# Post-norm with the weight product first, a split FFN block preparation, and two FFN slices inside the attention loop's last steps

## What was changed

The post-norm `x + pt * r * g` was (square, root) then `t = (pt * r) * g` then `x = x + t`. Now the second pass is `t = pt * g`, which does not read the root `r`, and the third is `x = t * r + x`. The second pass is ordered behind the square, not behind the root. The square's discarded output goes to another buffer: in the FFN to the PSUM banks of `pp[0]`.

The first mixing tile's residual blocks and the second tile's first blocks get fixed buffers and other load times, and three of the second tile's blocks are prepared inside `out_stage` where there were two. `conv_a(3)` moves in front of `b_unit(2)`. The sixth of the eight `b_mm` units moves from step 1 to the front of the loop. `prep3` is split: square and root at the end of step i (4 to 7), scaling in step i + 1 (5 to 8), transposes at steps 6 to 9. The FFN's first two slices are issued in step 16, ahead of that step's `t_p`, with output buffers of their own, and the order of the slices starts with 4 and 5.

```diff
         def post(pt, bk, xs, g, gkey, store, junk):
             def one():
-                square(pt[:, :], bk, jnk[:, :] if junk else tj[:, :], "jk" if junk else tk, i, ss)
+                jb, jk = junk if junk is not None else (pp[0][:, :], ["bk0", "bk1"])
+                square(pt[:, :], bk, jb, jk, i, ss)
                 finish_rstd(i, ss, r)
             def two():
-                stt(t[:, :], pt[:, :], r, g[:, :], MUL, MUL, bk + ["st%d" % i, gkey], [tk])
+                tt("dve", tm0[:, :], pt[:, :], g[:, :], MUL, bk + [gkey, "sq%d" % i], ["tm0"])
             def three():
-                tt("dve", xt[xs], xt[xs], t[:, :], ADD, [xk, tk], [xk])
+                stt(xt[xs], tm0[:, :], r, xt[xs], MUL, ADD, [xk, "tm0", "st%d" % i], [xk])
...
             cv_unit(t, 3, lambda h: ln_norm(4, 8) if h == 0 else None)
+            conv_a(3)
             b_unit(2)
             n_t(0, 2)
-            conv_a(3)
             b_unit(3)
...
+        XS0 = [21, 0, 1, 2, 4, 9, 5, 6]
+        XN0 = [3, 10, 0, 1, 2, 3, 4, 10]
+        def bf0(b):
+            if b == 0:
+                lres(4)
+                lres(5)
+                lnext(1)
+            if b == 1:
+                lres(6)
+                lres(7)
         def ex0(b):
-            if b in (0, 2, 5, 6):
-                i = {0: 0, 2: 1, 5: 2, 6: 3}[b]
-                xn[i] = load_x(x_d[8 + i])
+            if b in (4, 5, 6):
+                lnext(b - 2)
+            if b in (2, 4, 6):
+                pn1(b // 2 - 1)
             if b in (3, 5, 7):
-                pn1((b - 3) // 2)
-            if b in (4, 6):
-                pn2((b - 4) // 2)
+                pn2(b // 2 - 1)
             if b in (6, 7):
                 t_x(b - 6, hp[b - 6], "act")
...
-        b_mm(0, 5)
+        b_mm(0, 6)
...
+        def prep31(i):
+            k, ss, r = rstd(128)
+            square(xt[x3[i]], ["x%d" % x3[i]], jnk[:, :], ["jk"], k, ss)
+            finish_rstd(k, ss, r)
+            return k, r
+        def prep32(i, tok):
+            s = hsc[0] % hslots[0]
+            hsc[0] += 1
+            return prep2((s,) + tok, xt[x3[i]], "x%d" % x3[i], G2, "G2")
...
+            if i >= 3:
+                po[i - 3][0]()
             if 1 <= i <= NB:
                 sc_norm(i - 1)
             if i >= 3:
-                po[i - 3][0]()
-            if i >= 3:
                 po[i - 3][1]()
...
             if i == 1:
-                b_mm(5, 8)
+                b_mm(6, 8)
+            if i == NB:
+                for k in range(2):
+                    ffn_slice(0, GORD[k], sgx[k][:, :], "sgx%d" % k)
...
+            if 5 <= i < 9:
+                h3p[i - 5] = prep32(i - 5, h3r[i - 5])
             if 2 <= i < NB + 2:
                 po[i - 2] = attn_out(i - 2, xa[i - 2])
-            if i in (4, 6, 7, 8):
-                k = {4: 0, 6: 1, 7: 2, 8: 3}[i]
-                x3[k] = xa[k]
-                h3p[k] = prep3(k)
-            if i in (5, 7, 8, 9):
-                k = {5: 0, 7: 1, 8: 2, 9: 3}[i]
-                t_3(k, h3p[k], "act")
+            if 4 <= i < 8:
+                x3[i - 4] = xa[i - 4]
+                h3r[i - 4] = prep31(i - 4)
+            if 6 <= i < 10:
+                t_3(i - 6, h3p[i - 6], "act")
...
         def final_post(pt, bk, xs, B):
             for h in range(2):
-                act(tmt[0][1][:, h * 512:(h + 1) * 512], pt[:, h * 512:(h + 1) * 512], AF.Square, [bk[h]], ...)
+                act(pp[0][:, hs[h]], pt[:, hs[h]], AF.Square, [bk[h]], ...)
+                tt("dve", tm0[:, hs[h]], pt[:, hs[h]], G4[:, hs[h]], MUL, ...)
             (root on GpSimd, as before)
             for h in range(2):
-                stt(tm0[:, hsl], pt[:, hsl], r, G4[:, hsl], MUL, MUL, ...)
-                tt("dve", xt[xs][:, hsl], xt[xs][:, hsl], tm0[:, hsl], ADD, ...)
+                stt(xt[xs][:, hs[h]], tm0[:, hs[h]], r, xt[xs][:, hs[h]], MUL, ADD, ...)
                 out_toks.append(dma("sp", "xsf%d" % h, out_d[ORD[B]][:, hs[h]], ...))
```

More of the change, by code:

```diff
@@ L292, in build_program @@
         xw = buf([128, 2, D], F32, Z0 + 8192, ["x12", "x13"])
-        xq = buf([128, D], F32, Z0 + 18432, ["x5"])
+        xq = buf([128, 2, D], F32, Z0 + 16640, ["x5", "x6"])
+        sgx = [buf([128, FT], F32, Z0 + 6144, ["sgx0"]), buf([128, FT], F32, Z0 + 34816, ["sgx1"])]
+        x21 = buf([128, D], F32, U0 + 34816, ["x21"])
         hT = gbuf([128, 8, TT], BF16, U0, ["h%d" % b for b in range(8)], "hT")
@@ L329, in build_program @@
         assert SB_BASE + o <= SB_END, o
-        xt = ([xr[:, i, :] for i in range(4)] + [x4[:, :], xq[:, :], None, None, None] + [xv[:, i, :] for i in range(2)]
+        xt = ([xr[:, i, :] for i in range(4)] + [x4[:, :], xq[:, 0, :], xq[:, 1, :], None, None] + [xv[:, i, :] for i in range(2)]
               + [xg[:, :]] + [xw[:, i, :] for i in range(2)] + [xu[:, i, :] for i in range(4)]
-              + [xy[:, i, :] for i in range(3)])
+              + [xy[:, i, :] for i in range(3)] + [x21[:, :]])
         jnk = buf([128, D], BF16, U0 + 32768, ["jk"])
-        tmt = [(tm0, sbt([128, D], BF16, C0 + 16384)), (tmp1, sbt([128, D], BF16, U0 + 26624))]
+        jn0 = sbt([128, D], BF16, U0 + 26624)
         hst = [hsC[:, 0, :], hsC[:, 1, :], hs2[:, :]]
@@ L404, in square @@
         def square(src, srckeys, junk, junkkey, i, ss):
-            act(junk, src, AF.Square, srckeys, [junkkey, "st%d" % i], scale=1.0 / 32.0, accum_out=ss)
+            act(junk, src, AF.Square, srckeys, list(junkkey) + ["st%d" % i, "sq%d" % i], scale=1.0 / 32.0, accum_out=ss)
         hsc = [0]
@@ L413, in prep1 @@
             hsc[0] += 1
-            square(xap, [xkey], hst[s][0:n, :], "hs%d" % s, i, ss)
+            square(xap, [xkey], hst[s][0:n, :], ["hs%d" % s], i, ss)
             finish_rstd(i, ss, r, n)
@@ L443, in t8 @@
             copy_on(eng, dst, pv[:, 0:8 * n].rearrange("p (k n) -> p k n", n=n), [bk], dkeys)
-        tmc = [0]
-        tset = [[0, 1]]
         pend = []
@@ L452, in flush, with post @@
                 pend.pop(0)()
-        def post(pt, bk, xs, g, gkey, store, junk=False):
+        def post(pt, bk, xs, g, gkey, store, junk):
             i, ss, r = rstd(128)
[L456 to L459, removed]
+            xk = "x%d" % xs
             def one():
-                square(pt[:, :], bk, jnk[:, :] if junk else tj[:, :], "jk" if junk else tk, i, ss)
+                jb, jk = junk if junk is not None else (pp[0][:, :], ["bk0", "bk1"])
+                square(pt[:, :], bk, jb, jk, i, ss)
                 finish_rstd(i, ss, r)
             def two():
-                stt(t[:, :], pt[:, :], r, g[:, :], MUL, MUL, bk + ["st%d" % i, gkey], [tk])
+                tt("dve", tm0[:, :], pt[:, :], g[:, :], MUL, bk + [gkey, "sq%d" % i], ["tm0"])
             def three():
-                tt("dve", xt[xs], xt[xs], t[:, :], ADD, [xk, tk], [xk])
+                stt(xt[xs], tm0[:, :], r, xt[xs], MUL, ADD, [xk, "tm0", "st%d" % i], [xk])
                 if store is not None:
@@ L690, in outproj @@
             return post(pt, bk, xs, G1, "G1", None if t == 1 else
-                        lambda: dma("sp", "xst%d" % xs, x1_d[B], xt[xs], ["x%d" % xs], ["x1_%d" % B]), t == 1)
+                        lambda: dma("sp", "xst%d" % xs, x1_d[B], xt[xs], ["x%d" % xs], ["x1_%d" % B]),
+                        (jnk[:, :], ["jk"]) if t == 1 else (jn0[:, :], ["tm1"]))
         def mid(t, after_conv, fill, fill_t):
@@ L797, in build_program, with load_s, lres, lnext @@
         build_wc(3)
-        def xres_load(t, b):
-            return load_x(x_d[t * 8 + b])
+        def load_s(s, src, reads=()):
+            dma("sp", "x%d" % s, xt[s], src, list(reads), ["x%d" % s])
+            return s
         xres = {}
[L804 to L811, removed]
         xn = {}
         hp = {}
-        def out_stage(t, extra):
+        XS0 = [21, 0, 1, 2, 4, 9, 5, 6]
+        XN0 = [3, 10, 0, 1, 2, 3, 4, 10]
+        def lres(b):
+            xres[b] = load_s(XS0[b], x_d[b])
+        def lnext(b):
+            xn[b] = load_s(XN0[b], x_d[8 + b])
+        for b in (1, 2, 3):
+            lres(b)
+        lnext(0)
+        mid(0, lambda: None, lambda: None, lambda: None)
+        lres(0)
+        def out_stage(t, before, extra):
             prev = None
             for b in range(8):
-                if b + 3 < 8:
-                    xres[b + 3] = xres_load(t, b + 3)
+                before(b)
                 flush()
@@ L834, in pn2 @@
             hp[b] = px2(pt1[b], xn[b])
+        def bf0(b):
[6 more added lines that the diff above has]
+                lres(7)
         def ex0(b):
-            if b in (0, 2, 5, 6):
-                i = {0: 0, 2: 1, 5: 2, 6: 3}[b]
-                xn[i] = load_x(x_d[8 + i])
+            if b in (4, 5, 6):
+                lnext(b - 2)
+            if b in (2, 4, 6):
+                pn1(b // 2 - 1)
             if b in (3, 5, 7):
-                pn1((b - 3) // 2)
-            if b in (4, 6):
-                pn2((b - 4) // 2)
+                pn2(b // 2 - 1)
```

(51 more changed lines are left out.)

## The program it belongs to

```python
def rmsnorm(x, g):
    y = x * lax.rsqrt(jnp.mean(x * x, axis=-1, keepdims=True) + RMS_EPS)
    return y * g

def reference(x, mem, ...):                      # x (1, 16384, 1024) float32
    mem_n = rmsnorm(mem, mem_norm_g)
    x = x + rmsnorm(parallel_conv_mixer(rmsnorm(x, mix_pre_g), ...), mix_post_g)
    x = x + rmsnorm(memory_cross_attention(rmsnorm(x, xa_pre_g), mem_n, ...), xa_post_g)
    x = x + rmsnorm(swiglu_ffn(rmsnorm(x, ffn_pre_g), w_gate, w_up, w_down), ffn_post_g)
    return x

def memory_cross_attention(h, mem_n, w_q, w_k, w_v, w_o):     # 4 heads of 256
    p = softmax(q @ k.T / 16);  return (p @ v) @ w_o

def swiglu_ffn(h, w_gate, w_up, w_down):                      # 1024 -> 2816 -> 1024
    return (silu(h @ w_gate) * (h @ w_up)) @ w_down
```

## Baseline

| | |
|---|---|
| time, median of 3 (lowest to highest) | 927.37 us (926.38 to 928.23) |
| the profiled execution's own time | 928.54 us |
| span of its slowest core, core 2 | 927.0 us |
| spans of the 8 cores | 922.5 to 927.0 us |
| TensorE busy | 868.8 us (94%) |
| VectorE busy | 390.2 us (42%) |
| ScalarE busy | 306.9 us (33%) |
| GpSimd busy | 137.7 us (15%) |
| mean granted TensorE clock, core 2 | 0.982 |
| attention loop, about | 300 to 448 us |
| FFN up to the last product, about | 448 to 919 us |

### Profiler output for the unedited kernel

One profiled execution on the slowest core, in us unless ns is written; L12 is line 12 of the kernel. 1 busy time (PEld: TensorE's weight loads), 2 busy tenths in 40 slices (PEclk: granted clock), 3 DMA queues, 4 the chain that ended last, 5 costly groups with the idle time before them and its releaser, 6 DMA issues.

```text
span 927.0 us, 13250 instructions; the slowest of 8 cores (922.5 to 927.0 us)
## 1 busy us (share of the span) xinstructions
PE 868.8 (94%) x4936; PEld 440.0 (47%) x4936; DVE 390.2 (42%) x500; ACT 306.9 (33%) x552; POOL 137.7 (15%) x293
## 2 busy tenths in 40 slices
PE   2899998999998888899899999999999999999996
PEld 1756444555763444454344444444444444444442
DVE  1477647337447566667532113222132221321213
ACT  2432445432545565665332111232112321111101
POOL 3221114121114132321121001000010000100000
PEclk9999999999999998999899999999999999999999
DMA  9597048468893355575899011310113101120011
GB/s 196 141 193 158 1 118 266 142 134 146 167 226 55 60 133 125 152 168 136 202 184 182 1 46 46 122 61 1 46 46 124 58 1 46 46 92 0 1 46 68
DMA packets 25311, 95.85 MB, mean 103 GB/s; under 512 B 2944, under 2 KB 3072, under 8 KB 24480
## 3 DMA queue, kind: packets, MB, share of 16 engines
q0 software_dynamic: 7776, 33.03, 22.8%
q1 hardware_dynamic: 17472, 61.97, 19.4%
HBM read 107.05 MB, written 20.97 MB: 138 GB/s over the span
## 4 chain that ended last, share of the span: by engine, by line
PE 84%; DVE 5%; ACT 4%; issue 3%; DMA 2%; POOL 1%; SPq 0%; DVEq 0%; ACTq 0%; POOLq 0%
PE pp L372 81%; ACT t L352 4%; PE pp L431 3%; DVE t L365 2%; DMA t<-x 2%; DVE t L989 1%; DVE t L359 1%; POOL t L355 1%; DVE t L355 0%; POOL t L359 0%; POOL t L375 0%; DVE t L369 0%; POOL t L1081 0%; SPq L375 0%; DVEq L187 0%
## 5 line engine op out<-in xcount | busy, mean ns | idle before, releaser
L372 PE MATMUL pp<-t,t 128*128 128x512 bf16 (+2 forms) x4272 | 835.7, 357 | 9.9 <-ACT t L352 3.8
L372 PEld LDWEIGHTS pp<-t,t 128*128 128x128 bf16 x4272 | 398.9, 99 | 422.5 <-issue 26.2
L352 ACT ACTIVATE t<-pp 128x512 f32<-128x512 f32 (+6 forms) x233 | 178.5, 775 | 509.1 <-PE pp L372 469.5
L355 DVE TENSOR_TENSOR t<-pp,t 128x512 bf16<-128x512 f32 (+2 forms) x124 | 91.6, 743 | 220.9 <-PE pp L372 191.4
L365 DVE SCALAR_TENSOR_TENSOR t<-pp,t,t 128x1024 f32<-128x1024 f32 (+1 forms) x49 | 61.8, 1261 | 169.1 <-POOL t L355 169.1
L359 POOL TENSOR_SCALAR t<-t 128x1 f32<-128x1 f32 (+2 forms) x102 | 30.9, 303 | 649.7 <-ACT t L352 638.4
L365 DVE SCALAR_TENSOR_TENSOR t<-t,t,t 128x1024 bf16<-128x1024 f32 (+2 forms) x51 | 65.3, 1283 | 61.5 <-POOL t L355 49.2
L431 PE MATMUL pp<-t,t 128*128 128x128 bf16 (+1 forms) x664 | 50.0, 227 | 40.8 <-DVE t L365 24.0
L355 DVE TENSOR_TENSOR t<-t,t 128x1024 f32<-128x1024 f32 (+3 forms) x58 | 72.8, 1259 | 5.9 <-DVE t L365 5.5
L431 PEld LDWEIGHTS pp<-t,t 128*128 128x128 bf16 (+1 forms) x664 | 43.5, 102 | 56.5 <-issue 47.4
L355 POOL TENSOR_TENSOR t<-t,t 128x1 f32<-128x1 f32 (+2 forms) x103 | 64.7, 628 | 15.3 <-POOL t L359 0.4
(11 more groups left out here) (26 smaller groups left out, 60.6 us busy)
## 6 DMA issues: line engine op xcount, KB each, us to landing
t<-x SPq DMA_DIRECT2D x68, 512.0 KB, 6.6
x<-t SPq DMA_DIRECT2D x24, 512.0 KB, 4.8
t<-w_gu POOLq DMA_DIRECT2D x22, 512.0 KB, 6.8
out<-t SPq DMA_DIRECT2D x15, 512.0 KB, 2.8
t<-w_dn POOLq DMA_DIRECT2D x6, 768.0 KB, 17.6
t<-gains SPq DMA_DIRECT2D x6, 512.0 KB, 9.8
t<-w_ing POOLq DMA_DIRECT2D x8, 256.0 KB, 16.6
t<-w_inc POOLq DMA_DIRECT2D x4, 512.0 KB, 11.1
```

The costliest lines, as they stand in the source:

```text
L352: S.op("act", lambda e: e.activation(out=out, in_=in_, func=func, **kw), reads, writes)
L355: S.op(eng, lambda e: e.tensor_tensor(out=out, in0=in0, in1=in1, op=op), reads, writes)
L372: S.op("pe", lambda e: e.matmul(out, lhsT=lhsT, rhs=rhs, start=start, stop=stop), reads, writes, signal)
```

## Timing with the edit

The kernel now needs 2.8% less time.

The changed kernel takes 901.25 us against 927.5 us on the same chip: ratio 0.9715, 95% interval 0.9696 to 0.9734. In one of its four executions, 929.18 us, two cores of one die ran at a lower granted clock (0.96), and it is not in the ratio. The profiled execution took 901.29 us; its slowest core, core 0, has a span of 899.8 us.

The account below looks back on a forecast made before the run. TensorE was taken to bound the kernel, busy for almost the whole span, leaving only idle time elsewhere to win. 13 + 4 + 2.5 + 1.5 + 1.4 = 22.4 us off 927.4 gave 905 us, range 897 to 917.

Parts of the forecast that it names:

- 13 us of idle time: Attention loop, 300 to 480 us: of 18.9 us TensorE idle, mostly transposes waiting for softmax normalisation, 13 us should come back.
- 4 us of clock: Attention loop: the lowered clock, 0.91 to 0.95, costs about 10 us; with fewer gaps 4 us should come back.
- ScalarE would leave some waiting: Attention loop, FFN preparation steps: ScalarE stays nearly full, so some of the 18.9 us idle time remains.
- the fifth, at the last step, gets two FFN slices, work that is only moved: Attention loop's last step: the fifth stall is filled with two FFN slices; no separate size, counted within the 13 us.
- The second tile's start: Start of the second mixing tile: 3.4 us idle; three blocks prepared ahead instead of two should return 2.5 us.
- From the output projection into attention: Between output projection and attention: 3.7 us idle; earlier release of the accumulators should return 1.5 us.
- The tail: End of the kernel: two passes replace four behind the last root, saving about two adds of 0.69 us, 1.4 us.
- The FFN: FFN: it leaves TensorE no idle time, so the reordered scaling there should give nothing.
- The danger named, loads that make the squares wait: Second tile's earlier loads wait for stores, ScalarE's squares for loads; nothing won in the loop: about 931 us, slower 0.06.

## Review

### Why the prediction was right, and where its terms were not

The forecast was 905 us, 22.4 us faster than 927.4, with a range of 897 to 917. Measured were 901.25 us against 927.5, ratio 0.9715. The sum held, partly by luck: terms that were too small met one that had the wrong sign.

**The main cause.** VectorE works through one queue in order. In the kernel before, it stood in each of the four FFN block preparations inside the attention loop 3.4 to 3.7 us, at the preparation's scaling pass, until GpSimd's reciprocal root was there. Behind it stood the softmax normalisation, on which TensorE's transposes wait. VectorE's timeline before, one step (start us, us, engine, line, what, and the idle time ahead):

```profile
343.78 1.28 DVE L365 SCALAR_TENSOR_TENSOR t<-t,t,t 128x1024 bf16<-128x1024 f32 x1 [3.45 <-POOL t L355]
344.98 0.17 DVE L1001 RECIPROCAL t<-t 128x4 f32<-128x4 f32 x1
345.26 1.48 DVE L359 TENSOR_SCALAR t<-t,t 128x256 bf16<-128x256 bf16 x4
346.66 1.28 DVE L365 SCALAR_TENSOR_TENSOR t<-pp,t,t 128x1024 f32<-128x1024 f32 x1
```

The last of these lines is the post-norm's first pass, which needs a root of its own. Behind the long wait it finds that root done. When only the preparation was split, the same pass stood 1.4 to 2.9 us for its root, and behind it the softmax maximum, on which ScalarE's exponentials wait. So the first wait hid a second one. Splitting the preparation takes away the first, multiplying by the weight first takes away the second. Over the six steps from the first preparation on, the split alone saved 8.9 us, the post-norm order alone 2.5, both together 15.1, the whole change 14.7 of 64.9 us. By times, the split alone kept 0.9937 of the time, the post-norm order alone 0.9851, both 0.9748, the whole change 0.9715. The Trainium skill, "DVE: scalar operands, raw-bit mode, write accounting and state across instructions", section 5 ("Flops that outlive an instruction"), calls VectorE's queue one in-order queue; the traces agree, with the normalisation directly behind a pass that waited 3.45 us.

**The attention loop: 13 us of idle time and 4 us of clock were forecast, 9.5 and 8.2 measured.** From the loop's start to the transposes of the second FFN tile's four blocks, before and after differ by 17.7 us (189.9 to 172.2), where 17 were forecast. That the totals meet is luck. TensorE's idle time there fell from 18.9 to 9.3 us, and its busy time, for the same work, from 171.1 to 162.9. With the two FFN slices moved back behind the loop and all else kept, 5.9 us of idle time and 159.8 of busy time are left: there the 13 us of idle time did come back, with 11.3 us of slow matmuls. By stretch the gain of the whole change was 3.9 at the first step (304.1 to 320.0 before, 295.3 to 307.3 after), 14.7 in steps 4 to 9, 0.4 in steps 10 to 13, and a loss of 1.3 behind them (these are the slowest cores; by the medians of the eight cores the loss is 2.7). That ScalarE would leave some waiting was right: two waits of 0.55 us.

**The step that failed: "the fifth, at the last step, gets two FFN slices, work that is only moved".** This is the move of two slices of the first FFN tile's product into the loop's last step, ahead of the transposes that stalled there. The slices did fill that wait (3.20 us before), and opened a larger one, 6.48 us, 20 us later, with a lower clock behind it; all eight cores show it, with 5.1 to 7.0 us. With the slices back behind the loop the kernel took 0.9631 of the time before, so that they cost 0.8%, some 8 us. Work that is "only moved" had been covering a chain from the end of an attention product through its post-norm, a store, the load of a block (5.41 us after, 5.07 before), seven weight loads on GpSimd and a root, 16.8 us long after and 17.4 before. The chain stands in the trace before, and the prediction did not ask what covered it. With the order of those weight loads behind the loaded block removed, the wait fell to 1.77 us and the time to 0.9625, slices in place.

**The clock was mis-sized.** I took 4 us back of about 10 in the loop; 8.2 came back there, and 9.9 over the whole span, as the fall of TensorE's busy time at an unchanged 4936 matmuls. What a lower clock costs is seen at the new hole: after 6.48 us of idling, four matmuls took 1.71 us, 0.43 each, where 32 take 6.91, 0.22 each. The Trainium skill, "TensorE: Matmul & The Clock Gate", section "What's actually happening", gives two levels, 1.2 and 2.4 GHz; these two durations agree, and a mean of 0.91 is a mixture.

**The second tile's start: 2.5 us forecast from preparing three blocks ahead instead of two, 5.2 measured** (32.5 to 27.3). The 3.4 us of waiting went, and so did the slow matmuls behind it (16 took 5.30 us, now 3.62). But the post-norm order alone, with two blocks prepared ahead, already returned 3.5 there: it left a wait of 1.56 us and no slow matmuls. So most of this gain comes without the third block, which the prediction named as its cause. The other 1.7 us are not split by a run between the third prepared block, the new buffers and load times, and the short convolution moved ahead of it.

**Missing from the sum: the short convolution moved early, 3.9 us.** TensorE's wait of 2.24 us for VectorE at the first tile's first output product was in the trace before, and I left it out. Moving the last short convolution ahead of the unit before it, alone, gave a ratio of 0.9958, the same 3.9 us.

**From the output projection into attention, 1.5 forecast from earlier release of the accumulators.** Up to the first transposes in the loop 1.0 us came back (16.1 to 15.1), with one more 0.9 us unit of prepared matrix now in front: the size was right. The 3.9 us after it are probably in part that unit, which stood in the loop's step 1 before (the post-norm order alone left a wait of 2.8 us there that the changed kernel does not have); the move was not run alone.

**The tail: 1.4 forecast, 0.7 measured.** VectorE's passes shrank as counted, from 3.1 us to 1.4. But from the last pass to the end of the span 3.1 us went by instead of 2.4, with the two stores issued closer together.

**The FFN: nothing forecast.** From the second tile's fourth block to the last product it took 425.5 us before and after. That was right.

**The danger named, loads that make the squares wait,** did not come: from 120 to 173 us TensorE is idle for 0.04 us.

### What to carry to other kernels

In an in-order queue count every wait for a short result of another engine, not only the one that the profile names: a long one can hide the next, and then both have to go together, as here, where 8.9 and 2.5 us alone were 15.1 together. Let a pass that frees a buffer use only what is there already, and leave the late factor to a pass that comes a step later. Before independent work is moved into a hole, look at what that work covers where it stands; if it hides a chain of fixed length, the hole moves with it, unless the chain is cut first.

### What the runs showed of the hardware

A wait can cost more than its length: the 17.3 us of idle time that went took 9.9 us of slow matmuls with it. Not each wait does: before the change, at the start of the second mixing tile, a wait of 3.4 us was followed by 16 matmuls in 5.30 us on core 2, and in 3.62 us on cores 4 and 5. I had not expected GpSimd to matter for TensorE: its seven weight loads took 3.8 us to issue, and the wait for a DMA ahead of them 4.7 us, both ahead of a root of 0.57 us. A product of PSUM with a weight takes VectorE as long as the scaled product that it replaced (1.23 us against 1.28 for 128x1024), so that the reordering is free: its busy time was 390.2 us before and 390.4 after.
